# Seven block products instead of eight in three of four down chunks of each feed-forward

## The chip, the cores and the metric

One Trainium2 chip, and one of its cores. The metric is the device time of one execution in microseconds (us); lower is better.

## The reference

One step of a two-layer encoder on 576 token columns (512 of a new stream, 64 of a running one), all in float32. Layer 0 mixes tokens with a state-space mixer, layer 1 with a gated MLP; after each mixer comes a layer norm, then a feed-forward, then a layer norm again:

```
def sq_relu_ffn(x, w1, w2):
    return jnp.square(jax.nn.relu(x @ w1)) @ w2
...
        x = layer_norm(DN_ALPHA * x + mix, ln1_g[i], ln1_b[i])
        x = layer_norm(DN_ALPHA * x + sq_relu_ffn(x, ffn_w1[i], ffn_w2[i]), ln2_g[i], ln2_b[i])
```

`w1` is 1024 x 4096, `w2` is 4096 x 1024. The change touches both feed-forwards and little else.

## The kernel before

Everything is kept transposed: a tile is 128 features (partitions) by 576 tokens, and the tokens are two halves of 288 (`HT`). The weights come as a stream of 241 units of 128 x 1024 floats. A unit holds one output tile of 128 features for 1024 input features, so eight 128 x 128 blocks (`KT`). SyncE loads unit u into slot u mod 4 (`RING`) of `wraw` once TensorE is done with unit u-4 (the semaphore `gemm_done`). Float32 is multiplied in three parts: a value is split into a rounded high part (fp32r) and the rest. For a weight unit these are `wh` and `wl` (`wl` lies over `wraw`), made by Pool (GpSimd) in the feed-forwards: a small `tick` (L557), the rounding (L558) and the subtraction (L560). A unit is 48 matmuls: eight blocks x three parts (`wh`·high, `wh`·low, `wl`·high) x two token halves (`unit`, L656). TensorE writes two pairs of PSUM banks in turn (slot s = u mod 2); `slot_evac` says that VectorE (DVE) has read a slot, and TensorE waits for it before it writes there again.

A feed-forward of 64 units runs in blocks of eight, in the order of `FFN_BLOCKS`: up 0, up 1, down 0, up 2, down 1, up 3, down 2, down 3. Up chunk c makes eight tiles of the hidden 4096 (1024 features per chunk). Per up unit DVE applies the deferred layer norm (`normalized`: L2006 reads PSUM, L2009 multiplies by `rstd`, SBUF by SBUF), ScalarE (ACT) takes relu and the square twice (L1351, L1355 `hq`, L1356 `hh`), and DVE subtracts to get the low part (`hidden_lo`, L2026). During up 0 and up 1 each pair of up units also normalizes one tile of the residual `r` (`residual_tile`, L2015 and L2018). A down chunk multiplies 1024 hidden features by `w2` and adds each of eight output tiles to `r` (`residual_add`, L1802). The last down chunk goes with the next layer norm (`last_block`, `end_block`). Each engine runs its own instruction list in order; a wait stops all that is behind it on that engine.

## Time and profile before

| | |
|---|---|
| time, median of 3 runs | 1677.28 us (1677.14 to 1677.29) |
| profiled execution, span | 1675.7 us |
| TensorE matmul busy | 1657.4 us, 99% |
| DVE busy | 915.7 us, 55% |
| Pool busy | 697.9 us, 42% |
| ACT busy | 526.4 us, 31% |
| mean granted TensorE clock | 0.997 of full |

The span runs from the first to the last instruction of the profiled execution, and the median of the unprofiled runs is 1.6 us above it. The two feed-forwards are about 520 to 925 us and 1259 to 1664 us of the span. PE is TensorE, PEld its weight loads; matmuls overlap in the profile, so the duration of one (some 294 ns) is more than its distance to the next.

### The profile page before, as it was taken

What the parts mean: (1) busy time and instruction counts of PE and PEld (TensorE: products, weight loads), DVE (VectorE), ACT (ScalarE), POOL (GpSimd) and SP (SyncE); (2) the same over time, 40 slices, a digit from 0 to 9 for tenths busy, and PEclk for the clock granted to TensorE, in tenths of its full rate; (3) what the DMA queues carried; (4) which work ended last, traced back from release to release, by engine and by line L of the source; (5) the groups of instructions that cost most, each with busy time, mean ns of one, the idle gap of its engine ahead of it and who ended that gap; (6) DMA issues with size and microseconds to landing.
All of it is one profiled execution on the core that took longest, in us unless ns stands there. A gap on an engine that the chain in (4) does not pass through costs nothing.

```text
span 1675.7 us, 31321 instructions
## 1 busy us (share of the span) xinstructions
PE 1657.4 (99%) x12242; PEld 1619.5 (97%) x12242; DVE 915.7 (55%) x1720; ACT 526.4 (31%) x883; POOL 697.9 (42%) x577
## 2 busy tenths in 40 slices
PE   9999999999999999999999999999999999999996
PEld 9999999999999999999999788999999999999996
DVE  7789999999756441322226624895365531313225
ACT  4555545565224330311202512221024411303105
POOL 0000000000456565555555365455556565565552
PEclk9999999999999999999999999999999999999998
DMA  5223333323222222222222322322222222222222
GB/s 195 82 96 102 101 102 101 97 75 107 73 89 77 82 82 88 75 88 88 77 88 88 115 87 87 96 70 76 82 83 76 88 79 85 87 77 88 84 80 70
DMA packets 44453, 149.16 MB, mean 89 GB/s; under 512 B 5056, under 2 KB 10816, under 8 KB 43072
## 3 DMA queue, kind: packets, MB, share of 16 engines
q1 hardware_dynamic: 37888, 129.98, 23.3%
q10 hardware_dynamic: 6464, 17.74, 3.4%
q8 instruction: 74, 1.21, 0.3%
q14 instruction: 27, 0.22, 0.0%
HBM read 142.55 MB, written 5.15 MB: 88 GB/s over the span
## 4 chain that ended last, share of the span: by engine, by line
PE 98%; DVE 1%; ACT 1%; DMA 0%; issue 0%; ACTq 0%; DVEq 0%
PE ps L656 80%; PE ps L922 5%; PE ps L642 2%; PE ps L643 2%; PE ps L644 2%; PE ps L825 1%; PE ps L808 1%; PE ps L994 1%; PE ps L802 1%; PE ps L800 1%; PE ps L815 1%; DMA xr<-x 0%; PE ps L944 0%; PE ps L945 0%; PE ps L855 0%; PE ps L676 0%
## 5 line engine op out<-in xcount | busy, mean ns | idle before, releaser
L656 PE MATMUL ps<-h,wh 128*128 128x288 f32 x2944 | 506.5, 294 | 0.0
L560 POOL TENSOR_TENSOR wl<-wraw,wh 128x1024 fp32r<-128x1024 f32 x184 | 450.2, 2447 | 15.3
L656 PEld LDWEIGHTS ps<-h,wh 128*128 128x128 f32 x2944 | 427.9, 188 | 0.7 <-issue 0.7
L557 POOL TENSOR_TENSOR tick<-tick 128x1 f32<-128x1 f32 x184 | 44.8, 243 | 900.0 <-DMA wraw<-wstream 466.7
L656 PE MATMUL ps<-xh,wh 128*128 128x288 f32 x1888 | 409.1, 298 | 0.0
L656 PE MATMUL ps<-xl,wh 128*128 128x288 f32 x1888 | 406.8, 297 | 0.0
L656 PE MATMUL ps<-xh,wl 128*128 128x288 f32 x1888 | 406.2, 297 | 0.0
L656 PE MATMUL ps<-h,wl 128*128 128x288 f32 x1472 | 311.9, 293 | 0.0
L656 PEld LDWEIGHTS ps<-xh,wl 128*128 128x128 f32 x1888 | 306.0, 189 | 0.0
L656 PEld LDWEIGHTS ps<-xh,wh 128*128 128x128 f32 x1888 | 304.7, 189 | 1.3 <-issue 1.2
L656 PEld LDWEIGHTS ps<-xl,wh 128*128 128x128 f32 x1888 | 304.8, 189 | 0.0
L656 PEld LDWEIGHTS ps<-h,wl 128*128 128x128 f32 x1472 | 235.0, 188 | 0.0
L1802 DVE TENSOR_TENSOR r<-ps,r 128x576 f32 (+1 forms) x70 | 53.1, 758 | 311.1 <-PE ps L656 297.1
L558 POOL TENSOR_SCALAR wh<-wraw 128x1024 fp32r<-128x1024 f32 x184 | 197.4, 1073 | 0.0
L2006 DVE SCALAR_TENSOR_TENSOR ta<-mean,cd,ps 128x576 f32<-128x576 f32 x64 | 52.1, 814 | 230.4 <-ACT cd L1349 230.4
L1349 ACT ACTIVATE cd<-ps 128x2 f32<-128x2 f32 x64 | 10.9, 171 | 321.1 <-PE ps L656 321.1
L1351 ACT ACTIVATE rl<-ta,cd 128x576 f32<-128x576 f32 x64 | 49.8, 778 | 118.4 <-DVE ta L2009 118.4
L1560 DVE SCALAR_TENSOR_TENSOR acc<-raw,cpar,acc 128x579 f32<-128x579 f32 x96 | 79.0, 823 | 3.4
L922 PE MATMUL ps<-wh,h 128*128 128x512 f32 x272 | 77.5, 391 | 1.3 <-ACT v L1398 0.7
L1473 DVE TENSOR_TENSOR wl<-wraw,wh 128x1024 fp32r<-128x1024 f32 x55 | 67.1, 1220 | 1.5 <-ACT wh L1036 1.0
L1036 ACT ACTIVATE wh<-wraw 128x1024 fp32r<-128x1024 f32 x55 | 58.4, 1061 | 21.6 <-DMA wraw<-wstream 21.3
L922 PEld LDWEIGHTS ps<-wh,h 128*128 128x128 f32 x272 | 50.2, 185 | 14.3 <-ACT v L1398 1.2
(257 smaller groups left out, 1892.5 us busy)
## 6 DMA issues: line engine op xcount, KB each, us to landing
wraw<-wstream SPq DMA_DIRECT2D x240, 512.0 KB, 3.4
acb<-acum_scratch ACTq DMA_DIRECT2D x8, 1152.0 KB, 6.1
out_y<-r SPq DMA_DIRECT2D x8, 288.0 KB, 2.3
xr<-x ACTq DMA_DIRECT2D x4, 288.0 KB, 6.4
xr<-x SPq DMA_DIRECT2D x4, 288.0 KB, 6.3
hs<-ssm_in ACTq DMA_DIRECT2D x8, 128.0 KB, 6.0
out_ssm_s<-hsn ACTq DMA_DIRECT2D x8, 128.0 KB, 6.1
out_ssm_p<-hp ACTq DMA_DIRECT2D x8, 128.0 KB, 1.9
```

The lines of the kernel that those rows point to most:

```text
L557: pool.tensor_tensor(m.tick[:, 1:2], m.tick[:, 0:1], m.tick[:, 0:1], ALU.add)
L558: pool.tensor_scalar(m.wh[:, s], m.wraw[:, s], 1.0, 1.0, ALU.mult, ALU.mult).then_inc(S.w_hi, 1)
L560: pool.tensor_tensor(m.wl[:, s], m.wraw[:, s], m.wh[:, s], ALU.subtract).then_inc(S.w_ready, 1)
L642: mm(out, w_hi, x[0], start=start, stop=False)
L656: last = mm(m.ps[:, 2 * s + h, 0:moving.shape[-1]], part, moving, start=(k, n) == (0, 0), stop=(k, n) == (KT - 1, 2))
L922: return mm(m.ps[0:n, V_BANK[t], :], x[:, k, t * P:t * P + n], w[:, s, kk * 512:kk * 512 + 512], start=(k, part) == (0, 0), stop=(k, part) ...
L1036: f(m.wh[:, u % RING], m.wraw[:, u % RING], ACT.Copy).then_inc(S.w_hi, 1)
L1351: f(m.rl[:, j], m.ta[:, j], ACT.Relu, bias=m.cd[:, j, 1:2], scale=-1.0).then_inc(S.rl_ready, 1)
L1473: tt(m.wl[:, s], m.wraw[:, s], m.wh[:, s], ALU.subtract).then_inc(S.w_ready, 1)
L1560: stt(a, r[:, k:k + CONV], m.cpar[:, j, k:k + 1], a, ALU.mult, ALU.add).then_inc(S.conv_tap, 1)
L1802: tt(r, bank_pair(m, s), r, ALU.add).then_inc(m.slot_evac[s], 1)
L2006: stt(halves(ta), m.mean[:, :, :], m.cd[:, j, 0:1], bank_pair(m, u % 2), ALU.mult, ALU.subtract).then_inc(m.slot_evac[u % 2], 1)
```

## The change

A down chunk's product for a pair of output tiles is a 2 x 2 block product: weights A11, A12 (unit a, input tiles 0 to 3 and 4 to 7) and A21, A22 (unit b), times hidden tiles B11, B12 (tiles 0 to 3, token half 0 and 1) and B21, B22 (tiles 4 to 7). In down chunks 0, 1 and 2 the changed kernel forms the seven products of Strassen's scheme in Winograd's form instead of eight. Each is four blocks x three parts, 12 matmuls of 288 columns, so a pair takes 84 matmuls instead of 96. To that end:

- The order of the steps is that of `FFN_STEPS`: after the four pairs of up chunk c comes the first pair of up chunk c+1, and only then down c. Loops (`Fori`) of the feed-forward are written out. An up pair now makes hidden tiles i and i+4.
- Per hidden pair of chunks 0 to 2 DVE forms four sums and differences of hidden blocks (`hidden_sums`), ACT rounds them (`hidden_sums_hi`), DVE takes the low parts (`hidden_sums_lo`).
- Per pair of down units DVE forms four sums of weight blocks of 128 x 512 (`weight_sums`), ACT rounds the weights and three of the sums (`weight_sums_hi`, five pieces of 512 and one of 1024), and Pool takes seven low parts of 128 x 512 (`split_sums`) in place of two ticks, two roundings and two subtractions of 128 x 1024.
- TensorE (`sum_products`) runs a pair in four stages of 24, 24, 24 and 12 matmuls, interleaving two products at a time in different banks; one product (A11·B11) is summed over the three chunks in banks 4 to 7. DVE adds the others to `r` and to `dsum` (`down_pair`); in down 2 four more additions fold `dsum` and the bank of A11·B11 into `r`.
- The residual tiles are normalized two at a time in up pairs (0,1), (0,2), (0,3), and one in (0,0) and (1,0) (`RESIDUALS`), instead of one per pair over eight pairs.
- Many one-purpose semaphores are merged. The stream's order in DRAM follows the new steps.

```
+FFN_STEPS = [("up", 0, 0), ("up", 0, 1), ("up", 0, 2), ("up", 0, 3), ("up", 1, 0), ("down", 0, None),
+             ("up", 1, 1), ("up", 1, 2), ("up", 1, 3), ("up", 2, 0), ("down", 1, None),
+             ("up", 2, 1), ("up", 2, 2), ("up", 2, 3), ("up", 3, 0), ("down", 2, None),
+             ("up", 3, 1), ("up", 3, 2), ("up", 3, 3), ("down", 3, None)]
+RESIDUALS = {(0, 0): (0,), (0, 1): (1, 2), (0, 2): (3, 4), (0, 3): (5, 6), (1, 0): (7,)}
...
 Pool
+    def split_sums(q, u):
...
+        pool.wait_ge(S.w_hi, u + 1)
+        pool.wait_ge(S.ws_sum, 4 * q + 3)
+        low(m.wl[:, a, 0:HALF], m.wraw[:, a, 0:HALF], m.wh[:, a, 0:HALF]).then_inc(S.ws_lo, 1)
+        pool.wait_ge(S.ws_hi, 4 * q + 1)
+        low(m.sum_l[n][:, :], m.sum_s[n][:, :], m.sum_h[n][:, :]).then_inc(S.ws_lo, 1)
...
 TensorE
+        if p == 0:
+            pe.wait_ge(S.hid_sum_lo, pair_of(layer, c + 1, 0))
...
+        pe.wait_ge(m.slot_evac[s0], slot_turn(u))
+        pe.wait_ge(S.ws_lo, 5 * q + 2)
+        terms((bank_p, wh_a, wl_a, 0, 0, c == 0, c == 2),
+              (bank_b, m.sum_h[n1], m.sum_l[n1], 0, 3, True, True)).then_inc(S.st_done, 1)
+        pe.wait_ge(m.slot_evac[s1], slot_turn(u + 1))
+        pe.wait_ge(S.ws_lo, 5 * q + 4)
+        terms((bank_c, wh_b, wl_b, 0, 4, True, True),
+              (bank_d, m.sum_h[n2], m.sum_l[n2], 0, 5, True, True)).then_inc(S.st_done, 1)
+        pe.wait_ge(S.st_acc, 3 * q + 1)
+        pe.wait_ge(S.ws_lo, 5 * q + 5)
+        pe.wait_ge(S.w_ready, u + 1)
+        terms((bank_a, wh_a, wl_a, 4, 1, True, True),
+              (bank_b, m.sum_h[n4], m.sum_l[n4], 0, 2, True, True)).then_inc(S.gemm_done, 1)
+        pe.wait_ge(S.st_acc, 3 * q + 2)
+        pe.wait_ge(S.w_ready, u + 2)
+        terms((bank_c, wh_b, wl_b, 4, 6, True, True)).then_inc(S.gemm_done, 1)
...
 ACT
+    def weight_sums_hi(q, u):
+        f(m.wh[:, a], m.wraw[:, a], ACT.Copy).then_inc(S.w_hi, 1)
+        act.wait_ge(S.ws_sum, 4 * q + 1)
+        f(m.sum_h[n1][:, :], m.sum_s[n1][:, :], ACT.Copy).then_inc(S.ws_hi, 1)
...
+    def ffn(layer, u0):
+                hidden_unit(layer, c, i, 0, u0)
+                if i == 0 and c > 0:
+                    weight_sums_hi(pair_of(layer, c - 1, 0), u0 + DOWN_AT[c - 1])
+                hidden_unit(layer, c, i, 1, u0)
...
 DVE
+    def hidden_sums(layer, c, i):
+        tt(to[:, 3:5], m.hq[:, :, 1], m.hq[:, 0], ALU.subtract).then_inc(S.hid_sum, 1)
+        tt(to[:, 5], m.hq[:, 1, 1], to[:, 3], ALU.subtract).then_inc(S.hid_sum, 1)
+        tt(to[:, 6], m.hq[:, 1, 0], to[:, 5], ALU.subtract).then_inc(S.hid_sum, 1)
+        hidden_low(lo[:, 0], m.hq[:, 0, 0], hi[:, 0])
+        hidden_low(lo[:, 1:3], m.hq[:, 1], hi[:, 1:3]).then_inc(S.hid_lo, 1)
...
+    def weight_sums(q, u, which):
+        if which == 0:
+            dve.wait_ge(m.w_in[a], 16 * (u // RING + 1))
+            dve.wait_ge(m.w_in[b], 16 * ((u + 1) // RING + 1))
+            tt(s1, a21, a22, ALU.add).then_inc(S.ws_sum, 1)
+            tt(s2, s1, a11, ALU.subtract).then_inc(S.ws_sum, 1)
+            tt(a21, a11, a21, ALU.subtract).then_inc(S.ws_sum, 1)
+        else:
+            tt(s4, a12, s2, ALU.subtract).then_inc(S.ws_sum, 1)
+
+    def down_pair(layer, c, p, u0):
+        tt(second, repeat(bank_b, 2), second, ALU.add).then_inc(S.st_acc, 1)
+        if p < 3:
+            weight_sums(q + 1, u + 2, 0)
+        tt(upper, repeat(bank_c, 2), upper, ALU.add).then_inc(S.st_acc, 1)
+        if p < 3:
+            weight_sums(q + 1, u + 2, 1)
...
+        if c == 2:
+            tt(r11, bank_p, r11, ALU.add).then_inc(S.st_fold, 1)
+            tt(d, bank_p, d, ALU.add).then_inc(S.st_fold, 1)
+            tt(r12, r12, d, ALU.add).then_inc(S.st_fold, 1)
+            tt(upper, upper, repeat(d, 2), ALU.add).then_inc(S.st_fold, 1)
...
+        tt(lower, bank_pair(m, s0), lower, ALU.add).then_inc(m.slot_evac[s0], 1)
...
+    def down_block(layer, c, u0):
+        down_pair(layer, c, 0, u0)
+        if c < 2:
+            hidden_sums(layer, c + 1, 0)
+        else:
+            hidden_tiles_lo(layer, 0)
+        down_pair(layer, c, 1, u0)
+        if c < 2:
+            hidden_sums_lo(layer, c + 1, 0)
...
```

## Rows read from the trace of the kernel before

**Rows 1.** The page: busy time by engine, and the chain that ended last.

```profile
PE 1657.4 (99%) x12242; PEld 1619.5 (97%) x12242; DVE 915.7 (55%) x1720; ACT 526.4 (31%) x883; POOL 697.9 (42%) x577
...
PE 98%; DVE 1%; ACT 1%; DMA 0%; issue 0%; ACTq 0%; DVEq 0%
```

**Rows 2.** Busy time by engine over the first feed-forward (window, then us and count per engine).

```profile
core 0: us, PE busy (x) PEld busy (x) DVE busy (x) ACT busy (x) POOL busy (x), PEclk, DMA share, GB/s
519.90:925.00 405.10, 405.10 (x3065) 404.68 (x3065) 137.73 (x182) 93.19 (x163) 232.89 (x190) 1.00 0.25 83
```

**Rows 3.** Timeline of DVE in down 0 (start us, us, ...): every second addition.

```profile
641.33 0.76 DVE L1802 TENSOR_TENSOR r<-ps,r 128x576 f32 x1 [5.41 <-PE ps L656]
...
653.80 0.76 DVE L1802 TENSOR_TENSOR r<-ps,r 128x576 f32 x1 [5.40 <-PE ps L656]
```

**Rows 4.** Timeline of ACT in up 1: the start of an up pair, then the next.

```profile
577.73 0.17 ACT L1349 ACTIVATE cd<-ps 128x2 f32<-128x2 f32 x1 [1.94 <-PE ps L656]
579.57 0.78 ACT L1351 ACTIVATE rl<-ta,cd 128x576 f32<-128x576 f32 x1 [1.68 <-DVE ta L2009]
580.38 0.69 ACT L1355 ACTIVATE hq<-rl 128x576 f32<-128x576 f32 x1
580.98 0.67 ACT L1356 ACTIVATE h<-rl 128x576 f32 x1
...
590.57 0.17 ACT L1349 ACTIVATE cd<-ps 128x2 f32<-128x2 f32 x1 [2.34 <-PE ps L656]
```

**Rows 5.** The chain in order of time: eight units of the mixer's output projection.

```profile
447.60 51.19 PE ps L656 x384
```

**Rows 6.** Timeline of DVE in up 1, the same pair as in Rows 4.

```profile
577.93 0.81 DVE L2006 SCALAR_TENSOR_TENSOR ta<-mean,cd,ps 128x576 f32<-128x576 f32 x1 [4.32 <-ACT cd L1349]
578.78 0.76 DVE L2009 TENSOR_TENSOR ta<-ta,rstd 128x576 f32<-128x576 f32 x1
```

**Rows 7.** Medians by line: two DVE lines, two Pool lines, one ACT line.

```profile
L1473 DVE TENSOR_TENSOR wl<-wraw,wh x55: 1204/1221/1228, 15.2 to 949.4; 128x1024 fp32r<-128x1024 f32 x55
...
L2026 DVE TENSOR_TENSOR h<-hq,h x11: 750/752/759, 560.3 to 620.3; 128x576 f32 x8, 128x576 fp32r<-128x576 f32 x3
...
L630 POOL TENSOR_TENSOR na<-na,mr x8: 790/794/811, 1655.8 to 1671.3; 128x288 f32<-128x288 f32 x8
...
L560 POOL TENSOR_TENSOR wl<-wraw,wh x184: 2360/2397/3185, 432.9 to 1638.5; 128x1024 fp32r<-128x1024 f32 x184
...
L1204 ACT ACTIVATE y<-gy x8: 1155/1168/1172, 93.3 to 441.8; 128x1152 f32<-128x1152 f32 x8
```

**Rows 8.** Groups by line over the whole span: ACT's rounding of a unit.

```profile
L1036 ACT ACTIVATE wh<-wraw 128x1024 fp32r<-128x1024 f32 x55 | 58.4, 1061 | 21.6 <-DMA wraw<-wstream 21.3
```

**Rows 9.** Timelines of Pool, then DVE, in the first up pairs of layer 0.

```profile
530.08 1.04 POOL L558 TENSOR_SCALAR wh<-wraw 128x1024 fp32r<-128x1024 f32 x1
531.21 2.77 POOL L560 TENSOR_TENSOR wl<-wraw,wh 128x1024 fp32r<-128x1024 f32 x1
...
529.31 0.75 DVE L2015 TENSOR_TENSOR r<-r,rstd 128x576 f32<-128x576 f32 x1
530.17 1.56 DVE L2018 TENSOR_TENSOR r<-r,mr 128x576 f32<-128x576 f32 x1
531.65 2.95 DVE L2026 TENSOR_TENSOR h<-hq,h 128x576 fp32r<-128x576 f32 x1
```

**Rows 10.** The page's DMA issues: weight units (KB each, median us to landing).

```profile
wraw<-wstream SPq DMA_DIRECT2D x240, 512.0 KB, 3.4
```

**Rows 11.** Windows at the end of the span (columns as in Rows 2).

```profile
1660.00:1665.00 5.00, 1.78 (x7) 0.76 (x5) 3.06 (x7) 4.07 (x9) 1.59 (x2) 0.91 0.33 118
1665.00:1670.00 5.00, 0.00 (x0) 0.00 (x0) 3.44 (x6) 4.09 (x9) 1.59 (x2) 0.50 0.17 61
```

More of the change, by code:

```diff
@@ L365, in __init__ @@
+        self.mr = put("mr", [P, 2, HT], offset=t0 + 14 * row)
+        self.mean = put("mean", [P, 2, HT], offset=t0 + 15 * row)
+        self.na = put("na", [P, 4, HT], offset=t0 + 23 * row)
+        self.te = put("te", [P, 2, T], offset=t0 + 23 * row)
+        self.dsum = put("dsum", [P, 4, HT], offset=t0 + 23 * row)
         self.again = put("again", [P, 2, 2 * KT], offset=t0 + 25 * row)
         self.cd = put("cd", [P, 2, 2], offset=t0 + 25 * row + 128)
+        part = 7 * HT * 4
+        places = [(h0 + 2 * part * n, h0 + 2 * part * n + part) for n in range(4)]
@@ new lines, in __init__ @@
+        places.append((t0 + 16 * row, t0 + 16 * row + part))
+        self.hid_h = [put(f"hid_h{n}", [P, 7, HT], F32R, offset=a) for n, (a, _) in enumerate(places)]
+        self.hid_l = [put(f"hid_l{n}", [P, 7, HT], F32R, offset=b) for n, (_, b) in enumerate(places)]
+        self.hid_s = [put(f"hid_s{n}", [P, 7, HT], offset=b) for n, (_, b) in enumerate(places)]
+        self.ta = put("ta", [P, 2, T], offset=h0 + 28 * row)
+        self.hq = put("hq", [P, 2, 2, HT], offset=h0 + 30 * row)
+        piece = HALF * 4
@@ L682, in last_block @@
+    def last_block(n, u0, xh, xl, half=half_of, first=0):
+        run_few(u0 + first, 6 - first, xh, xl, half=half)
         for h in range(2):
@@ L688, in last_block @@
                 for k in range(KT):
[L689 removed]
+                    last = products(m.ps[:, 2 * s + h, 0:HT], u % RING, k, (half(xh, k, h), half(xl, k, h)),
                                     k == 0, k == KT - 1)
@@ L726, in end_block @@
                 for k in range(KT):
-                    last = products(m.ps[:, 2 * s + h, 0:HT], u % RING, k, (half_of(xh, k, h), half_of(xl, k, h)),
+                    last = products(m.ps[:, 2 * s + h, 0:HT], u % RING, k, (half(0, k, h), half(1, k, h)),
                                     k == 0, k == KT - 1)
@@ new lines, in hidden_sums_lo, with hidden_tiles_lo @@
+    def hidden_sums_lo(layer, c, i):
+        dve.wait_ge(S.hid_sum_hi, pair_of(layer, c, i) + 1)
+        hidden_low(hidden_place(m, c, i, 1)[:, 3:7], m.hid_s[(4 * c + i) % HSLOTS][:, 3:7],
+                   hidden_place(m, c, i, 0)[:, 3:7]).then_inc(S.hid_sum_lo, 1)
+    def hidden_tiles_lo(layer, i):
+        hi, lo = hidden_place(m, 3, i, 0), hidden_place(m, 3, i, 1)
+        for j in range(2):
+            dve.wait_ge(S.hid_hi, 2 * hidden_pair(layer, 3, i) + j + 1)
+            last = hidden_low(lo[:, 2 * j:2 * j + 2], m.hq[:, j], hi[:, 2 * j:2 * j + 2])
+        last.then_inc(S.hid_lo, 1)
@@ L2040, in ffn @@
             if kind == "up":
-                up_pair(layer, u0 + 8 * b, c, 0)
-                with dve.Fori(1, 4) as i:
-                    up_pair(layer, u0 + 8 * b, c, i)
-                hidden_lo(layer, c, 3, 1)
+                normalized(layer, c, i, 0, u0)
+                if i == 0 and c > 0:
+                    for which in range(2):
+                        weight_sums(pair_of(layer, c - 1, 0), u0 + DOWN_AT[c - 1], which)
+                for k in RESIDUALS.get((c, i), ())[0:1]:
+                    residual_tile(layer, k)
@@ L2045, in ffn @@
+                normalized(layer, c, i, 1, u0)
+                if c == 3 and i > 0:
+                    hidden_tiles_lo(layer, i)
+                elif c < 3 and not (i == 0 and c > 0):
+                    hidden_sums(layer, c, i)
+                for k in RESIDUALS.get((c, i), ())[1:2]:
+                    residual_tile(layer, k)
+                if c < 3 and not (i == 0 and c > 0):
+                    hidden_sums_lo(layer, c, i)
             elif c == 3:
-                end_norm(u0 + 8 * b) if layer else layer_norm(1, u0 + 8 * b)
+                end_norm(u0 + DOWN_AT[c]) if layer else layer_norm(1, u0 + DOWN_AT[c])
@@ L2047, in ffn @@
             else:
-                block(u0 + 8 * b, "add", 2 * layer + 1)
+                down_block(layer, c, u0 + DOWN_AT[c])
     residual_first(U_WOUT + 6, 0, 0, 6)
```

420 lines of the change are left out of this document (280 added, 140 removed).

## The prediction

> **What bounds the kernel now.** I read the page first: TensorE is busy for 99% of the span, and it holds 98% of the chain that ended last [rows 1]. So each matmul taken away counts in full, as long as nothing new stops TensorE. Next the busy time by engine over the first feed-forward: in 405.1 us TensorE never rests, DVE works 137.7 us and Pool 232.9 us [rows 2]. Together these two make 370.6 us, close to the whole, which matters below. Then the timelines give the pace. In a down block every second addition comes 12.47 us after the last, so a pair of units (96 matmuls of 288 columns) goes at 129.9 ns a matmul [rows 3]. In an up block a pair takes 12.84 us, 133.8 ns [rows 4]. The output projection, 288 columns too, goes at (51.19 - 0.29) / 383 = 132.9 ns [rows 5]. The reader is to see that the pace is not one number, and that relu-squared tiles ran fastest.
>
> **What is taken away.** 24 pairs (three chunks of four, two layers) drop from 96 to 84 matmuls. They cost 24 x 12.47 = 299.3 us now. After it they cost 24 x 84 = 2016 matmuls at 129.9 to 133.8 ns: 261.9 to 269.7 us. Four of seven products stream sums of hidden blocks, and the weights change at every matmul; I take 132.5 ns, 267.1 us. The saving is 32.2 us (29.6 to 37.4). The Trainium skill (TensorE: Matmul & The Clock Gate, Back-to-back issue gap) gives a warm gap of N/2.4 + 2.5 ns, 122.5 ns at 288 columns; by it the saving would be an estimated 24 x 12 x 122.5 ns = 35.3 us. The rows here are slower than it in all three places.
>
> **What the added work costs alone.** DVE's SBUF operations take 752 ns at 576 elements and 1221 ns at 1024, 1.05 ns an element [rows 7]; so 0.45 us at 288, 0.68 at 512, 1.35 at 1152. Pool's subtraction takes 794 ns at 288 and 2397 ns at 1024 [rows 7], so 1.28 us at 512, or 1.2 if it overlaps its neighbour. ACT: 1.06 us for 1024 [rows 8], 1.17 for 1152 [rows 7], so 0.6 for 512. A weight unit lands 3.4 us after its issue [rows 10]. A pair of down units now lasts 84 x 0.1325 = 11.1 us. Pool needs 7 x 1.2 = 8.4 us of it, DVE some 6, ACT some 4: counted engine by engine, all is hidden.
>
> **Pool and DVE hold each other up.** The timelines in the first up pairs show it [rows 9]. DVE's L2018 starts at 530.17 while Pool's rounding runs until 531.12; it ends at 531.73, 0.61 us after, and took 1.56 us. Pool's subtraction, issued at 531.21, ends at 533.98, 2.25 us after DVE let go. DVE's L2026, issued at 531.65, ends at 534.60, 0.62 us after Pool. So an operation of DVE with both inputs in SBUF and any of these Pool operations run one after the other. Held times follow: 0.61 us at 576 elements, 0.54 at 512, 0.31 at 288, 1.2 at 1152 for DVE; 2.25 us for Pool's 1024, 1.12 for its 512, 0.9 for its rounding. DVE operations with one input in PSUM are free of it. The Trainium skill (SBUF — State Buffer, Who interferes with whom) says the same, and that it is an exclusive lock; the trace agrees with 1.56 and 2.95 us for 0.75.
>
> Held time per up pair: Pool 2 x 3.2, DVE 2 x 0.61 for L2009 and 3.35 for the new sums and low parts, 11.0 us of 12.84. With two residual tiles 2.4 more: 13.4, over 12.84. Per down pair: 7.9 + 2.2 = 10.1 of 11.1; in down 2 the folds add 0.9. There is hardly room, and both engines follow a fixed order, so the waits reach TensorE. I laid the operations out, in program order, with the durations and held times above.
>
> **Start of down, chunks 1 and 2 (four times).** T is the end of up pair (c,3), and the first down pair is due at T+12.84. DVE is in order: second `normalized` (0.85 + 0.76 us [rows 6]), then (after ACT's relu and squares [rows 4]) `hidden_sums`, the wait for ACT's rounding, `hidden_sums_lo`; only then `normalized` of the next up pair. Free of Pool this ends at T+7.9 and the next L2009 at T+9.5. From there ACT needs 0.78 + 0.69 + 0.4 (relu, square, high part) + 1.0 (rounding unit a, which stands behind them), and Pool 1.25 + 1.2 for the first two low parts: 5.5 us with hand-overs. TensorE starts at T+15.0, 2.1 us late. With Pool's splits in the way in pairs (c,1) to (c,3), `hidden_sums_lo` ends at T+9.8 instead, and TensorE is 4.0 us late. 4 x 4.0 = 16.0.
>
> **Up chunk 0 and its down (twice).** The residual tiles lie in the same DVE list. DVE falls behind: it reads the bank of (0,2)'s first unit 3.7 us after TensorE wants it, that of (0,3)'s first 1.8 us after. The first down pair starts 5.9 us late. 2 x 11.4 = 22.8.
>
> **`hidden_sums` between down pairs 0 and 1 (c = 0, 1; four times).** Its five operations (2.15 us held) take turns with Pool's last five low parts (5.6 us held), so DVE reads the bank of pair 1's first stage at 8.4 us in place of 4.1; the third stage is due at 6.4. 4 x 2.1 = 8.4.
>
> **Folds in down 2 (twice).** The last two have both inputs in SBUF and wait for a Pool part each; behind them is `lower`, which frees the bank for the next pair. It comes at 15.3 us of the first pair (due at 11.1) and about 2 us late in the next two. The fourth has no sums ahead of it and is in time. 2 x 8.1 = 16.2.
>
> **Clock.** At the end of the span TensorE thins out (1.78 us busy in 5) and then stops, and the mean clock falls to 0.91 and 0.50, which is 1.2 GHz [rows 11]. So a stop of several us may cost the pace after it. I charge the two longest stalls (5.9 us) with 1.9 us each, as if some 3.8 us of work then ran at half pace; that length is my estimate and no row shows it. 3.8.
>
> **Costed at nothing.** ACT's rounding beyond what is named lies beside matmuls (some 7 us of work a pair of 11). SP only loads later: unit a is free after the third stage and b at the end, so they land 2.0 and 3.6 us into the next pair, before DVE asks at 4.1. The last down chunk now waits for up (3,3), but 72 matmuls of other tiles (9.5 us) cover the 5 us that it needs. Written-out loops and merged semaphores: the blocks in loops and those without show the same gapless TensorE [rows 2, 5], so nothing; if wrong, a fraction of a us per block either way.
>
> **Sum.** Against the profile's own span: 1675.7 - 32.2 + 16.0 + 22.8 + 8.4 + 16.2 + 3.8 = 1710.7; the runs' median is 1.6 us above the span: 1712.3.
>
> **The rivals.**
> - *The lock does not reach TensorE.* If Pool and DVE happen to miss each other, only the bare chains stay: 2.1 us at four down starts, 3.6 at two: 15.6 us. 1677.3 - 32.2 + 15.6 = 1660.7, faster. For it: before, these two had 371 us of 405 and TensorE never waited [rows 2]. Against: the held times near 100% above. It decides once all stalls stay under 32.2 us. 0.20.
> - *It reaches TensorE half as much* (my layout is, and a turn won now and then gives 2 us): 1677.3 - 32.2 + 32 to 48 = 1677 to 1693. 0.22.
> - *The clock drops in every stall of 3.7 us or more*, ten of them: 8 x 1.9 us over my sum, 1728. For it: rows 11; against: the fall there came only after thinning and stop. 0.15.
> - *The scheme saves nothing in matmuls* is excluded by the count: only the pace is open, 29.6 to 37.4 us.
>
> **How the numbers follow.** The forecast, 1712, has 0.43; its own range is 1697 to 1724. About 0.2% (3.4 us) is what a measurement of this kernel can tell from no change. Faster comes from the first rival, 0.20; within 0.2% is the low edge of the second, 0.04; slower is the rest, 0.76. The range takes in most of the first rival and the clock's: 1659 to 1731.
>
> **What would show it.** TensorE: 11954 matmuls if all are recorded, and new idle time. Its waits at the first stage of `sum_products` should name Pool at down starts and DVE in down 2; waits in the up units of chunk 0 should name DVE. DVE's L2009 and the new sums should show means well above 0.75, and Pool's 512 part above 1.3 us. The down pairs without stall should come each 11.1 us. The prediction is wrong if TensorE's idle time in the feed-forwards is under 32 us in all: then the layout by hand was too strict. It is low if the granted clock falls below 1.00 in them.

## The result, and the profile after

The changed kernel takes 1732.9 us (median of 4 runs, 1731.2 to 1735.0) against 1677.3 us before: a ratio of 1.0332, interval [1.0318, 1.0347]. It is 55.6 us slower. The forecast was 1712.3 us in a range of 1659 to 1731: the direction came out, the size did not.

The page of the changed kernel, the lines that answer to [rows 1]:

```profile
PE 1652.2 (95%) x11954; PEld 1606.5 (93%) x11954; DVE 1214.6 (70%) x2016; ACT 636.7 (37%) x1051; POOL 784.4 (45%) x601
...
PE 72%; DVE 15%; ACT 6%; issue 3%; POOL 2%; DMA 2%; ACTq 0%; DVEq 0%; SPq 0%; POOLq 0%
```

There are 288 matmuls fewer, as the diff says. TensorE's share of the chain fell from 98% to 72%: for more than a quarter of the span something else now decides when it ends. DVE's busy time rose by 299 us.

The same count over the first feed-forward, which now ends at 953.8, 28.8 us later (columns as in [rows 2]):

```profile
519.90:953.80 433.90, 402.81 (x2921) 398.53 (x2921) 294.32 (x330) 148.40 (x247) 276.46 (x202) 0.98 0.25 78
```

There are 144 matmuls fewer here, as forecast. DVE shows 294.3 us in place of 137.7. Together DVE and Pool show 571 us in 434. Part of that is waiting: an operation that is held up by the other engine counts as busy (experiment 3 shows how much). TensorE rests 31 us.

What TensorE waited for (engine, tile, line, released by; us in total, times, longest):

```profile
PE ps L816 <- POOL sum_l L644: 26.0, 18, 4.7
PE ps L816 <- DVE r L2318: 15.2, 6, 3.0
PE ps L762 <- DVE ta L2219: 12.7, 4, 5.6
PE ps L816 <- DVE r L2294: 6.8, 4, 2.0
```

L816 is the matmul of `sum_products`. Pool's `sum_l` is the wait at the starts of the down blocks, DVE's L2318 (`lower`) the one behind the folds, L2294 the one at pair 1. L762 is the matmul of an up unit, and its waits for L2219 (`normalized`, the read of the bank) are those of up chunk 0.

I also took the distance from the start of each recorded matmul to the next, and counted what lies above 0.132 us. The distances over 0.65 us in the feed-forward of layer 0 (those of layer 1 are within 0.3 us of them):

| place | forecast, us | measured, us (at) |
|---|---|---|
| up chunk 0 | 3.7 + 1.8 | 1.0 (538.9) + 5.8 (552.8) |
| start of down 0 | 5.9 | 4.8 (586.9) |
| pair 1 of down 0, of down 1 | 2.1 each | 1.5 (610.8), 2.2 (713.8) |
| start of down 1, of down 2 | 4.0 each | 3.7 (692.1), 3.85 (795.8) |
| folds in down 2 | 4.1 + 2 + 2 | 3.2 + 2.4 + 2.4 + 0.8 (812.3 to 857.1) |
| sum over both layers | 63.4 | 63.3 |

So the waits came where the layout by hand had them, and their sum is the same; how much of that is luck, experiment 4 tells. Two things come on top. The granted clock, first a stretch behind the stall in up chunk 0, then one behind the start of down 2 (windows, columns as in [rows 2]):

```profile
557.00:565.00 8.00, 6.27 (x27) 6.30 (x28) 7.58 (x7) 2.67 (x7) 4.67 (x3) 0.57 0.00 0
800.00:804.00 4.00, 4.00 (x20) 4.00 (x20) 1.43 (x2) 2.47 (x4) 4.00 (x4) 0.57 0.00 0
```

0.57 is a mean of 1.2 GHz for most of the stretch and 2.4 GHz for the rest. In 4 us of uninterrupted work there are 20 matmuls recorded, where there were about 30 at full clock. There are five such stretches in each layer, each after a stall of 2.4 us or more, and the matmuls in them took 17.9 us more in all. Then short gaps outside these stretches, where a matmul of `sum_products` comes 0.16 to 0.65 us after the one before: 39 of them, 6.9 us. The kernel before has none of these three in its feed-forwards.

The pace of a down pair without a stall, from DVE's timeline (second addition to second addition of pairs 2 and 3 of down 0):

```profile
621.23 0.76 DVE L2294 TENSOR_TENSOR r<-ps,r 128x576 f32<-128x576 f32 x1 [1.22 <-PE ps L816]
...
633.14 0.76 DVE L2294 TENSOR_TENSOR r<-ps,r 128x576 f32<-128x576 f32 x1 [3.11 <-PE ps L816]
```

11.91 us, and not 11.1: 84 x 0.1327 = 11.15, and four short gaps with 0.77 together. The matmuls saved 30.9 us in all (what is left of the length of both feed-forwards without those three: 800.3 us before, 769.4 after). In the stages alone it was some 32; but the plain matmuls of down 3, which went at 130.0 ns before, take 132.7 now, and that gives back some 1.2. The sum closes: 63.3 + 17.9 + 6.9 - 30.9 = 57.2, against 1732.5 - 1675.7 = 56.8 for the spans.

### The profile page after: what moved, and what is told of

It is laid out like the page before. It is cut to its first block, busy times and chain, and to the rows that moved or that the text cites. A ratio compares the mean times of both kernels' runs of the same rounds, so it can differ in the third digit from the quotient of the medians.

```text
span 1732.5 us, 30250 instructions
## 1 busy us (share of the span) xinstructions
PE 1652.2 (95%) x11954; PEld 1606.5 (93%) x11954; DVE 1214.6 (70%) x2016; ACT 636.7 (37%) x1051; POOL 784.4 (45%) x601
## 4 chain that ended last, share of the span: by engine, by line
PE 72%; DVE 15%; ACT 6%; issue 3%; POOL 2%; DMA 2%; ACTq 0%; DVEq 0%; SPq 0%; POOLq 0%
PE ps L762 43%; PE ps L816 10%; PE ps L1095 5%; DVE ta L2222 2%; DVE ta L2219 2%; ACT ta L1521 2%; PE ps L748 2%; PE ps L749 2%; PE ps L750 2%; DVE hid_l L2233 2%; DMA wraw<-wstream 2%; PE ps L800 1%; ACT hq L1524 1%; DVE hid_s L2243 1%; PE ps L996 1%
## 5 line engine op out<-in xcount | busy, mean ns | idle before, releaser
L762 PE MATMUL ps<-xh,wh 128*128 128x288 f32 x1888 | 411.7, 299 | 13.9 <-DVE ta L2219 12.7
L762 PE MATMUL ps<-xl,wh 128*128 128x288 f32 x1888 | 408.8, 298 | 0.0
L762 PE MATMUL ps<-xh,wl 128*128 128x288 f32 x1888 | 408.0, 298 | 0.0
L627 POOL TENSOR_TENSOR wl<-wraw,wh 128x1024 fp32r<-128x1024 f32 x136 | 341.7, 2512 | 11.3
L762 PEld LDWEIGHTS ps<-xh,wh 128*128 128x128 f32 x1888 | 306.5, 191 | 16.4 <-issue 16.3
L762 PEld LDWEIGHTS ps<-xh,wl 128*128 128x128 f32 x1888 | 307.9, 190 | 0.0
L762 PEld LDWEIGHTS ps<-xl,wh 128*128 128x128 f32 x1888 | 306.7, 190 | 0.0
L644 POOL TENSOR_TENSOR wl<-wraw,wh 128x512 fp32r<-128x512 f32 x96 | 133.1, 1386 | 177.3 <-ACT wh L1550 129.2
L762 PE MATMUL ps<-h,wh 128*128 128x288 f32 x1088 | 190.5, 297 | 0.0
L816 PE MATMUL ps<-hid_h,wh 128*128 128x288 f32 x384 | 119.1, 310 | 48.2 <-POOL sum_l L644 26.0
L762 PEld LDWEIGHTS ps<-h,wh 128*128 128x128 f32 x1088 | 159.7, 189 | 0.7 <-issue 0.4
L2219 DVE SCALAR_TENSOR_TENSOR ta<-mean,cd,ps 128x576 f32<-128x576 f32 x64 | 51.9, 811 | 113.1 <-ACT cd L1519 113.1
L816 PEld LDWEIGHTS ps<-hid_h,wh 128*128 128x128 f32 x384 | 75.1, 196 | 54.7 <-issue 26.6
L762 PE MATMUL ps<-h,wl 128*128 128x288 f32 x544 | 116.5, 296 | 0.0
L816 PE MATMUL ps<-hid_l,wh 128*128 128x288 f32 x384 | 116.0, 302 | 0.0
L816 PE MATMUL ps<-hid_h,wl 128*128 128x288 f32 x384 | 115.9, 302 | 0.0
L644 POOL TENSOR_TENSOR sum_l<-sum_s,sum_h 128x512 fp32r<-128x512 f32 x72 | 114.6, 1591 | 0.0
L816 PE MATMUL ps<-hid_h,sum_h 128*128 128x288 f32 x288 | 87.7, 305 | 0.0
L762 PEld LDWEIGHTS ps<-h,wl 128*128 128x128 f32 x544 | 87.5, 189 | 0.0
```

What stands on the lines that cost most here:

```text
L627: pool.tensor_tensor(m.wl[:, s], m.wraw[:, s], m.wh[:, s], ALU.subtract).then_inc(S.w_ready, 1)
L644: return pool.tensor_tensor(out, of, rounded, ALU.subtract)
L762: last = mm(m.ps[:, 2 * s + h, 0:moving.shape[-1]], part, moving, start=(k, n) == (0, 0), stop=(k, n) == (KT - 1, 2))
L816: return mm(bank, w, hidden_place(m, c, i, part == 1)[:, x], start=start and (i, part) == (0, 0), stop=stop and (i, part) == (3, 2))
L2219: stt(halves(ta), m.mean[:, :, :], m.cd[:, j, 0:1], bank_pair(m, u % 2), ALU.mult, ALU.subtract).then_inc(m.slot_evac[u % 2], 1)
```

## Experiments

All times are medians, but for those said to be of one run. The kernel before took 1677.2 to 1677.4 in every comparison; ratios are to it. Each edit is against the changed kernel unless it says otherwise.

### 1. The folds behind `lower` (fold_late)

```
         tt(lower, bank_pair(m, s0), lower, ALU.add).then_inc(m.slot_evac[s0], 1)
         dve.wait_ge(S.gemm_done, u + 2)
         tt(half_of(m.r, 2 * p + 1, 0), bank_c, half_of(m.r, 2 * p + 1, 0), ALU.add).then_inc(m.slot_evac[s1], 1)
+        if c == 2:
+            (the four folds, each with its wait)
```

> The changed kernel with the folds of down 2 moved behind the two additions that free the banks (lower and the last half). Theory (the folds stand before lower on DVE, two of them wait for Pool): the four stalls in down 2 of each layer, 3.2, 2.4, 2.4 and 0.8 us, fall to under 0.5 us each, and the two stretches at 1.2 GHz that follow them in each layer (1.5 and 1.6 us) go: 2 x (8.0 + 3.1) = some 20 us faster than the changed kernel, near 1712. Rival (DVE's work in down 2 is simply too long for the pair, wherever it stands): the stall moves to the third stage of the next pair, and the time stays within 5 us of 1733.

1716.9 us, 1.0237 [1.0220, 1.0254]: 16.0 us less than the changed kernel. The stalls behind the folds shrank from 8.8 us a layer to some 2, of which 1.5 (0.9 in layer 1) stand behind the first pair, more than the expected 0.5. The forecast had priced them at 16.2 us for both layers. Two additions that free banks stood behind four that free nothing; to swap them costs nothing.

### 2. The weight sums of a down block's first pair one step earlier (start_early)

```
 DVE, step (c,3), behind hidden_sums and hidden_sums_lo
+                if i == 3 and c < 3:
+                    for which in range(2):
+                        weight_sums(pair_of(layer, c, 0), u0 + DOWN_AT[c], which)
 ACT, step (c,3), behind both hidden units; both are gone from step (c+1,0)
+                if i == 3 and c < 3:
+                    weight_sums_hi(pair_of(layer, c, 0), u0 + DOWN_AT[c])
```

> The changed kernel with the weight sums of each down chunk's first pair, and ACT's rounding of them, moved ahead by one step: DVE forms them behind hidden_sums of the last up pair, ACT rounds them behind hidden_sums_hi, both before the next up pair. Theory (the start of a down chunk is late because ACT's rounding and Pool's first two low parts stand behind normalized and the squares of the next up pair): the three waits of 4.8, 3.7 and 3.9 us per layer for Pool's sum_l go, and with them the two stretches at 1.2 GHz behind them: 2 x (12.4 + 3.1) = some 31 us faster than the changed kernel, near 1702. Rival (the lock between Pool and DVE is what is short): the same work now collides with the splits of the up units, normalized comes later, and at least half of the waits comes back at slot_evac: 10 to 15 us faster.

1728.2 us, 1.0304 [1.0286, 1.0321], only 4.7 less, below both expectations. The waits changed their name:

```profile
PE ps L816 <- DVE r L2318: 17.9, 6, 4.3
PE ps L762 <- DVE ta L2219: 12.6, 4, 5.4
PE ps L816 <- DVE r L2294: 9.9, 6, 2.0
PE ps L816 <- DVE ta L2219: 8.5, 2, 4.7
PE ps L816 <- POOL sum_l L644: 7.9, 14, 1.4
```

Pool's 26.0 us went to 7.9, and DVE took most of it. At the start of down 0 DVE is late itself (8.5 us in two waits): the Pool named in the list of waits was the last of two chains there, and the other was almost as late. The starts of down 1 and 2 did shrink, from 3.7 and 3.8 us to 1.5 and 1.3; part of that was lost again behind the first pair of down 2, where 3.2 us became 4.5, and in gaps of 0.7 to 1.4 inside first pairs.

### 3. No low part in the up units (pool_light)

```
+    def split_high(u):
+        ... (tick and rounding as before)
+        pool.memset(m.wl[:, s].bitcast(F32), 0.0).then_inc(S.w_ready, 1)
```

The low part of `w1` is left out; TensorE does the same number of matmuls.

> The changed kernel, but in the up units Pool writes zeros into wl instead of subtracting (the low part of w1 is left out): Pool reads SBUF 2.25 us less per unit and nothing else changes in any order. Theory (Pool and DVE hold each other up): the stalls of 1.0 and 5.8 us in up chunk 0 shrink to under 1.5 us together, the down starts of chunks 1 and 2 from 3.7 and 3.9 to some 2.1 us and that of chunk 0 from 4.8 to under 3.7; the mean of DVE's L2222 falls from above 1 us to 0.76 to 0.8. Rival (bare chains and program order alone): all these stalls stay within 0.3 us, since Pool's subtraction is not in their chains.

1704.9 us in one run, 28.0 less. The stalls of 1.0 and 5.8 us in up chunk 0 are gone, the starts of down 1 and 2 fell to 2.1 and 2.4; the start of down 0 stayed at 5.0, where under 3.7 was expected. The mean of `normalized`'s second operation (L2222) fell from 1.08 to 0.82 us. DVE, whose list is untouched, shows this on the page:

```profile
PE 1641.8 (96%) x11954; PEld 1597.8 (94%) x11954; DVE 1163.8 (68%) x2016; ACT 638.1 (37%) x1051; POOL 692.4 (41%) x601
```

1163.8 us in place of 1214.6 for the same 2016 instructions: 51 us of its "busy" time were waits for a Pool subtraction. This shows the lock in the up pairs. It does not show that the lock alone sets the starts, nor that all 28 us are the lock's: writing zeros takes Pool 0.95 us where the subtraction took 2.5, so Pool's own list is shorter too.

### 4. The clock kept up in the stalls (warm)

```
+        if p == 0:
+            for n in range(15):
+                mm(bank_b[:, 0:P], m.ones[:, :], m.ones[:, :], start=True, stop=True)
```

and 24 of the same ahead of up pair (0,3), 138 idle matmuls in all (six times 15 and twice 24). Each stands in a stall and writes to a bank that is written anew afterwards.

> The changed kernel with dummy matmuls of the ones matrix (128 columns, float32) in the stalls: 15 before the wait for ws_lo at each down start, 24 before the first unit of up pair (0,3); their results are overwritten. They last about 3.2 and 5.2 us, less than the stalls of 3.7 to 4.8 and 5.8 us. Theory (the clock falls because TensorE stands still in these stalls, and what follows then runs at half pace): the stretches at 1.2 GHz behind the up stall (2.7 us), the start of down 0 (1.6) and of down 2 (1.5) vanish: 2 x 5.8 = some 11 us faster, though TensorE does more. Rival (the low clock costs nothing beyond the stalls or comes anyway): same time or 1 to 2 us slower.

1734.1 us, 1.0335 [1.0318, 1.0352]: no change, though the half-clock stretches fell from ten to five (17.9 to 9.9 us). Those behind up chunk 0 and the start of down 2 went away; the one at the start of down 0, where 2.6 us of waiting stayed, did not. The dummies did not hold TensorE up, as the stall in up chunk 0 shows (the profile has two records for each of them):

```profile
552.74 5.52 PE L1081 MATMUL ps<-ones 128*128 128x128 f32 x48
558.45 0.51 PE L762 MATMUL ps<-xh,wh 128*128 128x288 f32 x2 [0.19 <-DVE ta L2227]
```

They end 0.19 us before DVE frees the bank. The second unit of that pair then starts at 565.1, and in the changed kernel at 568.0, 2.9 us later. But a new wait of 1.2 us follows at 571.2, and down 0 starts at 591.5 in place of 591.8, since DVE and Pool are not ready sooner. Behind the first pair of down 2 the stall is 4.4 us where it was 3.2. Over both feed-forwards the waits, with the dummies in them, are 70.3 us in place of 63.3. So these 8 us are no cost of their own: in such a stretch DVE and Pool catch up while TensorE is slow, and a TensorE at full clock waits for them instead. For the other 9.9 us no run shows it.

### 5. Less work in the residual tiles (no_res)

Tiles 1 to 6 are normalized in 8 of their 576 columns only, so most of the residual's norm is left out.

```
+        n = 4 if k in (1, 2, 3, 4, 5, 6) else HT
+        tt(r[:, :, 0:n], r[:, :, 0:n], m.rstd[:, :, 0:n], ALU.mult).then_inc(S.rn_scaled, 1)
```

> The changed kernel, but of residual tiles 1 to 6 DVE normalizes only 8 of 576 columns (the rest of them is left as it was): the two operations stay in the list and cost some 0.1 us each in place of 0.75. Theory (DVE's list in up chunk 0 is too long because the residual tiles come two at a time): the stalls of 1.0 and 5.8 us there go to zero and the start of down 0 falls from 4.8 to some 3.9 us, what chunks 1 and 2 show, so 2 x (6.8 + 0.9 + the 2.7 of slow clock behind it) = up to 21 us faster, near 1712. Rival (the new sums alone overload it): at least 3 us of stall per layer stay in up chunk 0.

1725.3 us in one run, 7.6 less; the stall in up chunk 0 is still 4.4 us (4.1 in layer 1), that at the start of down 0 3.1. More than 3 us of stall per layer stay, as the rival had it: less work on DVE does not free that place by itself.

### 6. The kernel before, with dense hidden tiles (dense)

Against the kernel before: relu is left out, so that the hidden tiles hold no zeros.

```
-            f(m.rl[:, j], m.ta[:, j], ACT.Relu, bias...
+            f(m.rl[:, j], m.ta[:, j], ACT.Identity, bias...
```

> The kernel before, with the relu left out (the hidden values are squares of all pre-activations, none of them zero). Nothing else changes. If TensorE's pace in the down blocks (130.0 ns a matmul) comes from their operands' zeros, it becomes the 133 ns of the output projection, and the time rises by 64 units x 48 x 3.3 ns = 10 us, near 1687. If it comes from addresses or order of instructions, pace and time stay as they are.

1677.3 us in one run, and the down blocks still go at 130.0 ns a matmul. The pace does not come from zeros in the data. Why down blocks run at 130.0, the projection at 133 and Strassen's stages at 132.6 stays open. It is not the seven products alone: down 3 of the changed kernel, which has none, runs at 132.7.

### 7 and 8. Rounding on ACT (act_round), and with other edits (combo)

ACT takes the rounding of the up units, three or four units ahead, and Pool only the subtraction; the `tick` goes too.

```
+        pool.wait_ge(S.w_hi, u + 1)
+        pool.tensor_tensor(m.wl[:, s], m.wraw[:, s], m.wh[:, s], ALU.subtract).then_inc(S.w_ready, 1)
 ACT
+                hidden_unit(layer, c, i, 0, u0)
+                round_ahead(u0, UP_AT[c, i] + 3)
```

> The changed kernel with the rounding of the up units (from the fifth unit of each feed-forward) moved from Pool to ACT, and the tick left out: Pool reads SBUF 0.95 us less per unit, ACT does 1.06 us more. Theory (the lock between Pool and DVE is short): the 0.9 us per unit come back where DVE waits, most in up chunk 0: stalls there from 6.8 to 3 to 4 us, down starts 0.5 us less each: 2 x (3.5 + 1.5) = some 10 us faster. Rival (ACT's list is as full as DVE's in these steps, and the rounding now stands in the chain relu, square, sums): no faster, or slower.

1741.2 us, 1.0381 [1.0364, 1.0398]: 8 us slower, with 82 us less on Pool (702.0). The starts of down 1 and 2 rose from 3.8 to some 6 us. ACT is 40% busy, but its roundings stand in the list ahead of the relu and squares that the next sums need.

Combo is this with the folds late and with `hidden_sums` of the next chunk behind down pair 2 in place of pair 0.

> The changed kernel with three edits: folds behind lower (as in the run fold_late), the up units' rounding on ACT (as in act_round), and the sums of the next chunk's first hidden pair moved from behind down pair 0 to behind down pair 2, away from Pool's low parts of the late first pair. If the gains add, 16 us of the first, some 10 of the second and 2 x 3.7 of the third (the stalls of 1.5 and 2.2 us per layer): near 1700. Rival (DVE and Pool have a fixed amount to do that does not fit, so that what one edit gives the next wait takes): less than half of the sum of the second and third, above 1708.

1725.0 us, 1.0283 [1.0266, 1.0300]: fold_late alone is 8 us faster, as the rival had it. The starts took 7.1, 5.9 and 6.1 us.

### 9 to 11. The low parts of the sums later (lo_later, lo_early, all4)

`hidden_sums_lo(c,i)` moves from the end of its step to behind the first `normalized` of the next pair, so that DVE frees a bank first; a second residual tile goes ahead of `hidden_sums`, where DVE waits for ACT's squares.

```
                 normalized(layer, c, i, 0, u0)
+                if i == 0 and c > 0:
+                    hidden_sums_lo(layer, c - 1, 3)
+                elif 0 < c < 3 and i > 1 or c == 0 and i > 0:
+                    hidden_sums_lo(layer, c, i - 1)
```

> The changed kernel with two moves in DVE's list of the up steps: the 1152-column hidden_sums_lo of a pair goes behind the first normalized of the next pair, and the second residual tile goes ahead of hidden_sums. Both then stand where DVE waited for ACT (2.2 us for squares and the next cd, 1.6 us for relu and hq). Theory (the order of the list, a chain DVE to ACT and back, sets the lateness, not the sum of the work): 1.3 to 2.9 us per up pair come back, the stalls of up chunk 0 (6.8 us a layer) shrink to under 2, the down starts by 1.3 us and more each: some 20 us faster, near 1713. Rival (the lock is used up, 13.4 us held in 12.84): the operations still wait for Pool, and under 8 us come back.

1725.9 us, 1.0285 [1.0270, 1.0301], 7 less. That is the rival's size (under 8). The stall in up chunk 0 stays at 5.8 us in layer 0 and falls to 3.8 in layer 1.

Lo_early is this with the early weight sums of experiment 2.

> lo_later, and in addition the weight sums of a down chunk's first pair one step earlier, on DVE and ACT, as in the run start_early. Alone that gave 5 us, since normalized then came late and TensorE waited for its bank (8.5 us in place of Pool's). Theory: with hidden_sums_lo out of that place normalized is in time, and all three down starts of a layer come with under 1 us of wait: 20 us and more below lo_later, near 1690. Rival (DVE's list is full here anyway): within 8 us of lo_later.

1729.7 us, 1.0318 [1.0302, 1.0334], 4 us more than lo_later and not 20 less. Now one operation holds the starts of all six down blocks:

```profile
PE ps L816 <- DVE hid_l L2233: 25.2, 6, 6.6
```

It is the low part that I had moved: `sum_products` waits for it, and it now stands behind a `normalized`.

All4 is lo_early with the folds late, and with the next chunk's `hidden_sums` cut in three pieces behind down pairs 0, 1 and 2.

> lo_early with the folds behind lower (16 us faster alone) and the next chunk's first hidden_sums in three pieces behind down pairs 0, 1 and 2. If each wait that was named is the whole of it, the feed-forwards keep only hand-overs of some 7 us and a few us at pair 1, and the 31 us of saved matmuls show: 1655 to 1670, faster than the kernel before. Rival (Pool and DVE hold some 90 to 98% of the time in down chunks, so turns lost there still reach TensorE): 10 to 25 us of stalls stay, 1675 to 1690.

1706.8 us, 1.0180 [1.0166, 1.0193], above both expectations. The stalls at pair 1 are gone; the starts are 5.1, 3.8 and 4.0 us. DVE's timeline around the start of down 1 (start, duration, in brackets the idle time ahead of it and what ended it):

```profile
687.35 0.68 DVE L2287 TENSOR_TENSOR sum_s<-wraw,sum_s 128x512 f32<-128x512 f32 x1
689.74 0.82 DVE L2221 SCALAR_TENSOR_TENSOR ta<-mean,cd,ps 128x576 f32<-128x576 f32 x1 [1.71 <-ACT cd L1519]
690.59 1.69 DVE L2224 TENSOR_TENSOR ta<-ta,rstd 128x576 f32<-128x576 f32 x1
692.21 2.42 DVE L2235 TENSOR_TENSOR hid_l<-hid_s,hid_h 128x1152 fp32r<-128x1152 f32 x1
```

TensorE wants to start at 690.8. DVE rests 1.71 us up to 689.74, then does two other operations, and only then the one that TensorE wants, held up by Pool besides. All that it needs was there in the gap.

### 12 and 13. That operation in the gap (lo_last), residual tiles spread (all6)

```
 against all4
-                if i == 0 and c > 0:
-                    hidden_sums_lo(layer, c - 1, 3)
...
                     for which in range(2):
                         weight_sums(pair_of(layer, c, 0), u0 + DOWN_AT[c], which)
+                    hidden_sums_lo(layer, c, 3)
```

> all4 with one operation moved: the low part of the sums of hidden pair (c,3) stands right behind the weight sums of that step, where DVE rested 1.7 us in all4 (688.0 to 689.7), and not behind the first normalized tile of up pair (c+1,0), where TensorE waited for it at all six starts of a down block. Theory that the order of DVE's list keeps TensorE late: the six starts (25.8 us of waits) shrink to what Pool's second low part and ACT's high parts leave, under 2 us each; the down blocks' other stalls stay; 1706.8 - 16 to 22 = 1685 to 1691. Rival, that the sum of held time is full and a stall only moves on: the starts shrink but the wait turns up at Pool's sum_l or at the first stage of pair 1, and the time stays at 1700 or above.

1689.6 us, 1.0072 [1.0057, 1.0088]: 17.2 us less by one operation moved, back into the step that it had in the changed kernel, but behind the early weight sums. Starts of down 1 and 2: 0.8 and 0.9 us. At down 0 a start of 2.2 us is left, with 2.1 and 1.4 in its first pair.

```
 all6, against lo_last
-RESIDUALS = {(0, 0): (0,), (0, 1): (1, 2), (0, 2): (3, 4), (0, 3): (5, 6), (1, 0): (7,)}
+RESIDUALS = {(0, 0): (0,), (0, 1): (1,), (0, 2): (2, 3), (0, 3): (4, 5), (1, 0): (6, 7)}
```

> lo_last, and the residual tiles laid out as 1, 1, 2, 2, 2 over the up pairs (0,0), (0,1), (0,2), (0,3), (1,0) in place of 1, 2, 2, 2, 1: DVE loses one residual tile (two operations, 1.5 us alone, 3.7 us when they wait for Pool) ahead of the bank of (0,2) and (0,3). Theory that lateness only comes from DVE's order and adds up from (0,1) on: the stall in up chunk 0 (5.8 us in layer 0, 3.8 in layer 1) falls by 2 to 4 us a layer, 4 to 8 us less than lo_last: 1678 to 1686. Rival, that (0,2) and (0,3) are full by themselves: less than 2 us in all against lo_last.

1687.1 us, 1.0056 [1.0043, 1.0070]. The stall in up chunk 0 went from 5.6 to 2.6 us, but the start of down 0 rose from 2.2 to 3.2 us (from 1.7 to 3.3 in layer 1), and 2.5 us came off in all, between the two expectations. The timelines of DVE and ACT around the next up pair name what is left:

```profile
564.09 1.12 DVE L2235 TENSOR_TENSOR hid_l<-hq,hid_h 128x288 fp32r<-128x288 f32 x2
566.98 0.81 DVE L2221 SCALAR_TENSOR_TENSOR ta<-mean,cd,ps 128x576 f32<-128x576 f32 x1 [1.77 <-ACT cd L1519]
...
564.21 1.17 ACT L1535 ACTIVATE hid_h<-hid_s 128x1152 fp32r<-128x1152 f32 x1 [1.24 <-DVE hid_s L2249]
565.28 1.61 ACT L1541 ACTIVATE r<-r,again 128x576 f32<-128x576 f32 x2
566.79 0.15 ACT L1519 ACTIVATE cd<-ps 128x2 f32<-128x2 f32 x1
```

DVE stood still for 1.77 us for a copy of 0.15 us, because two residual activations that nobody wanted yet stood ahead of it on ACT.

### 14 and 15. ACT's residual step behind that copy (res_act), one tile into a down pair (res_down)

```
 res_act, against all6
         f(m.cd[:, j], m.ps[:, 2 * (u % 2) + 1, HT:HT + 2], ACT.Copy).then_inc(S.cd_ready, 1)
+        for k in behind:
+            normed_residual(layer, k)
         act.wait_ge(S.t_ready, e + 1)
...
-        dve.wait_ge(S.rn_ready, 8 * (layer + 1))
         down_pair(layer, c, 0, u0)
 down_pair
+        if c == 0:
+            dve.wait_ge(S.rn_ready, 8 * layer + 2 * (p + 1))
```

> all6, with ACT's last step for a residual tile (one or two Identity activations, 0.8 us each) moved behind the copy of cd of the next up pair's first unit, on which DVE waited 1.0, 1.0, 1.8 and 0.9 us at the starts of (0,1) to (1,0) in all6; and each down pair of chunk 0 waits for its own two residual tiles and not for all eight (1.0 us). Theory that up chunk 0 is late by the order of ACT's list as well as DVE's: the chain gets 3 to 5 us shorter per layer, the stalls of 2.6, 3.2 and 1.7 us shrink to 5 us or less in all, the half-clock stretches behind them go (4.4 us in all); 1687.1 - 7 to 14 = 1673 to 1680, level with the kernel before or under it. Rival, that held time fills these pairs: DVE's idle time is taken by longer waits for Pool, and less than 3 us comes off.

1678.8 us, 1.0017 [1.0008, 1.0026]: 8.3 less, as expected.

```
 res_down, against res_act
-... (1, 0): (6, 7)}
+... (1, 0): (6,)}
         down_pair(layer, c, 1, u0)
+        if c == 0:
+            residual_tile(layer, 7)
```

> res_act with the eighth residual tile behind down pair 1 of chunk 0, and none beside the sixth pair's... up pair (1,0) has one tile (the seventh). 1.5 us of DVE work, 1.2 us of it held, leave the stretch ahead of the first down pair and go into a down pair that holds 10.1 of 11.1 us already. If order is what counts: 1 to 2 us less per layer at the start of down 0. Rival, that the down pair is full: a stall of 1 to 2 us at pair 2 or 3 of down 0 and no gain; within 2 us of res_act.

1677.3 us, 1.0002 [0.9993, 1.0011]: level with the kernel before, and 1.5 us under res_act, so no more than the rival's 2. Its page:

```profile
PE 1638.6 (98%) x11954; PEld 1593.0 (95%) x11954; DVE 1249.1 (74%) x2016; ACT 636.2 (38%) x1051; POOL 800.9 (48%) x601
```

The instructions are the same in number as in the changed kernel, DVE and Pool show 51 us more busy time, and the kernel is 55.6 us faster. What is left in the feed-forwards: 22.3 us of stalls over 0.65 us, 8.0 of short gaps and 3.1 at half clock, 33.4 in all, against 30.6 saved.

This last version does not always take its turns in the same way. Of its eleven executions seven took 1676.6 to 1677.4 us and four 1679.3 to 1679.8, and the profiled one, 1679.8, is of the four. In it the same operation of up chunk 0 stands like this in layer 0 and then in layer 1:

```profile
548.78 0.46 DVE L2254 TENSOR_TENSOR hid_s<-hq,hid_s 128x288 f32<-128x288 f32 x1
...
1290.43 2.51 DVE L2254 TENSOR_TENSOR hid_s<-hq,hid_s 128x288 f32<-128x288 f32 x1
```

In layer 1 it had to wait for a Pool subtraction (1290.17 to 1292.62), and operations ahead of it had waited too. DVE freed the bank late, and a stall of 4.0 us and a half-clock stretch followed that layer 0 does not have.

### 16. One more tile moved (res_even)

```
 against res_down
-... (0, 3): (4, 5), (1, 0): (6,)}
+... (0, 3): (4,), (1, 0): (5, 6)}
```

> res_down with the sixth residual tile in up pair (1,0) in place of (0,3), where down 0 starts 2.6 us late. Theory that the order of the lists still costs there: 1.5 us less per layer at that start, 1677.3 - 3 = 1674. Rival, that the tile is then late for down pair 0 and 1 or that held time is full: the stall moves on, within 1.5 us of res_down.

1684.1 us, 1.0041 [1.0027, 1.0054]. Both sides missed: it is 6.8 us slower. The start of down 0 kept its 2.6 us, and in both layers a stall of 1.9 us follows it, where the second residual tile of (1,0) stands ahead of the first addition of down 0; there are four half-clock stretches for two. But res_act has that stall too. The two traces do not show the whole difference: the profiled execution of res_even (1681.9 us) is the lowest of its five, that of res_down (1679.8) the highest of its eleven, and they are 2.1 us apart. How much of the 6.8 us is the one tile, and how much the turns that the other executions took, is open.

### 17. What the lock still costs (down_light)

Res_down with the edit of experiment 3, so again without the low part of `w1`.

> res_down, with Pool writing zeros to the low part of the w1 units in place of the subtraction (so the low part of w1 is left out), as in pool_light, which took 28.0 us off the changed kernel. This asks how much of what is left over the bare matmul time (23.2 us of stalls, 6.2 of short ones, 3.1 at half clock, 32.5 in all) is held time of the up pairs. Theory that the new order has taken the lateness of DVE and ACT away and the rest is the lock: the stalls in chunk 0 and at the starts go (16 us), 1659 to 1663. Rival, that the new order already hides the Pool's subtractions wherever they can be hidden and the rest is in the chains of DVE and ACT: 1670 or above.

1663.7 us in one run, 13.6 less than res_down, where the same edit had taken 28.0 off the changed kernel. It ends 0.7 us above the range of the first expectation and 6 below the second: stalls 11.0 us for 22.3, short gaps 6.6 for 8.0, none at half clock for 3.1. (The 23.2 us of stalls in the expectation hold a gap of 0.87 us in the mixer that the kernel before has too, and its 6.2 leave out the gaps under 0.3.) So the subtractions of the up pairs make up 13.6 us of what is left, through the lock or through Pool's own list, which gets shorter by the edit as well; half of what they cost the changed kernel went with the new order.

## Why the prediction was wrong, by its steps

Two steps failed: the term for the clock (3.8 us forecast, 17.9 measured), and the hand-overs that were costed at nothing (6.9 us). One thing came out in part by luck, the sum of the stalls.

- **What is taken away: right.** 30.9 us measured, 32.2 in the sum, inside the 29.6 to 37.4 given. The pace in the new stages was 132.6 ns, as taken; what is missing went in down 3, which was not in the sum.
- **Pool and DVE hold each other up: right.** Shown by pool_light's 51 us on DVE. The Trainium skill (SBUF — State Buffer, Who interferes with whom) calls it an exclusive lock; the profile agrees, with 2.42 us at 692.21 in all4 for an operation that takes 1.35 alone.
- **The stalls: right in place, and in sum partly by luck.** 63.3 us against 63.4. In up chunk 0 the first was 1.0 where 3.7 stood and the second 5.8 where 1.8 stood: the lateness built up one pair later than in my layout. The others were at most some 1 us off. The layout had TensorE at full clock but behind two stalls. Warm, with 8 us less at half clock, has waits of 70.3 us; so the layout had too little waiting for a full clock, and the slow stretches that it did not have hid the miss.
- **"Costed at nothing": wrong.** Hand-overs between stages were to cost nothing, "if wrong, a fraction of a us per block". They are 6.9 us in all, some 1 us a down block; a pair of 84 matmuls without a stall took 11.9 us, not 11.1, with four such gaps in it.
- **Clock: wrong by 14.1 us, the largest miss.** I charged two stalls with 1.9 us each, a size that no row showed; ten stretches at 1.2 GHz followed stalls from 2.4 us up, 17.9 us in all. That is the rival "the clock drops in every stall of 3.7 us or more", which gave 1728, though not as it was put: the clock fell at shorter stalls too, and not at every one of 3.7. The prediction's own sign for "low", a granted clock below 1.00 in the feed-forwards, did show (0.98). By spans the result is 21.8 us over the forecast (1732.5 against 1710.7): 14.1 + 6.9 + 1.3 for the smaller saving are 22.3, less 0.1 for the stalls and the 0.4 that the count does not close. The median of the runs is 1.3 us under the profiled execution (1734.2), so the times are 20.6 apart.
- **But what the clock took was not all TensorE's to win.** Warm removed 8 us of it and gained nothing. Read by its causes, the kernel is late by what DVE, Pool and ACT need, in their order, and at least those 8 us of the slow stretches are part of that time. My sum was made on the premise that TensorE catches nothing up and loses nothing between stalls, and the second half failed. The runs show the sum of all three, 88.1 us, where I had 67.2 (63.4 + 3.8).
- **"There is hardly room" was too strong.** I took the fixed order as given and full held time as the reason. The same 11954 matmuls and 2016 DVE instructions in another order (with one wait made narrower) run in 1677.3 us. Order was worth 55.6 us; down_light puts the part of Pool's subtractions in what remains at 13.6 us.

What stays open: most of res_even's 6.8 us; the pace of 130.0 against 132.6 ns; and what the clock would give back without the stalls that warm left. A version that beats the kernel before was not found. That would need the 33.4 us that are left in res_down to fall under the 30.6 saved by more than can be told from no change.

## What to carry to other kernels

When matmuls are traded for work on engines that were half idle, count the work along each engine's list and not by its share of the span: at every release that TensorE waits for, ask which operations stand ahead of it and who wants those. In the order of use, first what frees a bank or feeds TensorE next, then the rest into the gaps where the engine waits anyway; here one operation moved into a gap was worth 17 us, four additions swapped 16. A wait that is relieved alone shows the next chain behind it (start_early won 4.7 of a possible 26 us), so relieve both before you judge, and read the name in the list of waits as the last of several. And when a stall is followed by work at half clock, do not count both as losses: what TensorE loses there it may not have to wait for later.
